# Gates broadcast through device memory, and a router bias added by VectorE

### What does this kernel compute?

```python
m_lat = jnp.split((s_lat @ mod_w[l] + mod_b[l])[:, None, :], 6, axis=-1)
u = modulate(rmsnorm(h, norm_mix[l]), m_lat[0], m_lat[1])
y, _ = even_mixer(u, ...)           # layer 0: gated linear attention and long convolution
y = shortconv_mixer(u, ...)         # layer 1
h = h + m_lat[2] * y
v = modulate(rmsnorm(h, norm_ffn[l]), m_lat[3], m_lat[4])
f = hier_moe(v, rt_w_grp[l], rt_b_grp[l], rt_w_exp[l], rt_b_exp[l], ...)
h = h + m_lat[5] * f
# in hier_moe
lg = xt @ w_grp + b_grp             # 4 groups
le = xt @ w_exp + b_exp             # 32 experts; top group, then its top two experts
```

### Which lines change?

The gates go from `mod` to device memory and come back broadcast over the partitions, issued by GpSimd; the matmuls and copies are gone. The first layer's are written and read at the first attention head, the second layer's read once the first layer's expert rows are added. The bias is loaded on all partitions, and VectorE adds it where it copied the logits. In the second layer's routing six spare matmuls, until now only in the first layer's, stand in the place of the gate parts.

```diff
-        b_router = sb("b_router", [1, NG + NE])
+        b_router = sb("b_router", [P, NG + NE])
...
+        gate_rows = nc.dram_tensor("gate_rows", (2 * DEPTH, D), F32, kind="Internal").ap()
...
-                pool.dma_start(b_router[0:1, 0:NG], a["rt_b_grp"][l:l + 1]).then_inc(small_in, 16)
-                pool.dma_start(b_router[0:1, NG:], a["rt_b_exp"][l:l + 1]).then_inc(small_in, 16)
+                if l:
+                    pool.wait_ge(pos_mm, l * (TT + 1))
+                pool.dma_start(b_router[:, 0:NG], a["rt_b_grp"][l].partition_broadcast(P)).then_inc(small_in, 16)
+                pool.dma_start(b_router[:, NG:], a["rt_b_exp"][l].partition_broadcast(P)).then_inc(small_in, 16)
...
+            def gates_out():
+                pool.wait_ge(m_ready, NSEC)
+                for l in range(DEPTH):
+                    for g in range(2):
+                        pool.dma_start(gate_rows[2 * l + g].rearrange("(p j) -> p j", j=KC), mod[:, l, 3 * g + 2])\
+                            .then_inc(gate_out, 16)
+                pool.wait_ge(gate_out, 16 * 2 * DEPTH)
+
+            def gates_in(l):
+                for g in range(2):
+                    pool.dma_start(gates[:, g], gate_rows[2 * l + g].partition_broadcast(P)).then_inc(gate_in, 16)
...
                     pool.wait_ge(m_used, 2 * NSEC)
+                    gates_out()
+                    gates_in(0)
...
                     router_in(l + 1)
+                    pool.wait_ge(ov_left, 5 * (l + 1))
+                    pool.wait_ge(cy_used, TT * (l + 1))
+                    gates_in(l + 1)
...
-            def gate_part(l, g, half):
-                for j in range(KC):
-                    ins = nc.tensor.matmul(bank(gate_bank(l, g, half))[:, j::KC],
-                                           mod[:, l, 3 * g + 2, j:j + 1].to_broadcast([P, P]),
-                                           ident[:, half * 64:(half + 1) * 64], start=True, stop=True)
-                ins.then_inc(mod_bc, 1)
...
-                    if t % 2:
-                        if t == 1:
-                            pe.wait_ge(butterfly, 16)
-                        gate_part(0, t // 4, t // 2 % 2)
...
                     if kt == 1:
-                        pe.wait_ge(mod_gate, 4)
+                        pe.wait_ge(butterfly, 16)
...
-                        nc.tensor.matmul(lg, VTT[:, i % 2, j * P:(j + 1) * P], w_router[:, j], start=j == 0, stop=False)
-                    nc.tensor.matmul(lg, cst[0:1, K_ONE:K_ONE + P], b_router[0:1], start=False, stop=True)\
-                        .then_inc(lg_mm, 1)
+                        ins = nc.tensor.matmul(lg, VTT[:, i % 2, j * P:(j + 1) * P], w_router[:, j],
+                                               start=j == 0, stop=j == KC - 1)
+                    ins.then_inc(lg_mm, 1)
...
-                if l:
-                    pe.wait_ge(h_ready, 4 * TT)
-                    gate_part(1, 1, 0)
-                    gate_part(1, 1, 1)
                 table_of_rows(TT - 2)
-                if l == 0:
-                    spare(6, 2)
+                spare(6, 2)
...
                 pe.wait_ge(ov_left, 5)
-                gate_part(1, 0, 0)
-                gate_part(1, 0, 1)
...
-                pe.wait_ge(mod_gate, 6)
...
-                V.tensor_copy(gates[:, g, half * 512:(half + 1) * 512], bank(gate_bank(l, g, half)))\
-                    .then_inc(mod_gate, 1)
...
+                dve.wait_ge(gate_in, 32 * (l + 1))
+                dve.wait_ge(small_in, SMALL0 + 64 * l)
...
-                    link(V.tensor_copy(LG[:, i], bank(6)[:, 0:NG + NE]))
+                    link(V.tensor_tensor(LG[:, i], bank(6)[:, 0:NG + NE], b_router[:], ALU.add))
...
-                if l:
-                    gate_row(1, 1, 0)
-                    gate_row(1, 1, 1)
...
-                    if i in (3, 4):
-                        gate_row(1, 0, i - 3)
```

More of the change, by code:

```diff
@@ L272, in build @@
         mod_T = sem("mod_T")
-        mod_bc = sem("mod_bc")
         m_full = [sem(f"m_full{n}") for n in range(3)]
@@ L277, in build @@
         m_ready = sem("m_ready")
-        mod_gate = sem("mod_gate")
+        gate_out = sem("gate_out")
+        gate_in = sem("gate_in")
         mod_ready = sem("mod_ready")
@@ L443, in ds_place @@
             return bank(b)[:, (c // 2 % 4) * P:(c // 2 % 4 + 1) * P]
-        def gate_bank(l, g, half):
-            return ((4, 5, 6, 7), (2, 4, 0, 1))[l][2 * g + half]
         def slab(n, *dims):
@@ L2069, in _ @@
                 V.tensor_tensor(HSUM[:, t], HSUM[:, t], WIN[:, t], ALU.mult).then_inc(filt_win, 1)
-                if t % 2:
-                    gate_row(0, t // 4, t // 2 % 2)
             for g in range(2):
```

### What did one profiled run look like?

One profiled execution on the slowest core, in us unless ns is written; L12 is line 12 of the kernel. 1 busy time (PEld: TensorE's weight loads), 2 busy tenths in 40 slices (PEclk: granted clock), 3 DMA queues, 4 the chain that ended last, 5 costly groups with the idle time before them and its releaser, 6 DMA issues. The chain is left out here.

```text
span 2624.4 us, 33130 instructions
## 1 busy us (share of the span) xinstructions
PE 2447.1 (93%) x14399; PEld 1106.3 (42%) x14400; DVE 1019.1 (39%) x2030; ACT 332.5 (13%) x648; POOL 152.8 (6%) x171
## 2 busy tenths in 40 slices
PE   5999999969999999999999799999999999999991
PEld 3455445444555633333333544444556333333331
DVE  2687377736856522222221411010564222222214
ACT  2210333321011100000000410000111000000001
POOL 2000000001000000000000000000000000000000
PEclk8999999986999999999999899999998999999996
DMA  9476000110120699999997701010006999999975
GB/s 335 178 253 223 17 24 25 41 73 32 64 83 30 266 348 399 404 400 396 399 401 309 232 24 48 24 56 32 24 33 252 342 405 399 402 403 406 404 298 234
DMA packets 198669, 572.06 MB, mean 218 GB/s; under 512 B 14815, under 2 KB 51879, under 8 KB 163320
## 3 DMA queue, kind: packets, MB, share of 16 engines
q1 hardware_dynamic: 181128, 526.48, 53.1%
q0 software_dynamic: 17312, 43.16, 4.2%
q10 hardware_dynamic: 80, 0.26, 0.0%
HBM read 548.61 MB, written 38.01 MB: 224 GB/s over the span
## 5 line engine op out<-in xcount | busy, mean ns | idle before, releaser
L1619 PE MATMUL ps<-arena 128*32 128x512 f32 x6144 | 678.7, 594 | 8.0 <-DMA arena<-in_ex_w_dram 7.5
L1619 PEld LDWEIGHTS ps<-arena 128*32 128x32 f32 x6144 | 194.9, 110 | 423.4 <-issue 422.2
L1645 PE MATMUL ps<-arena 128*32 128x512 f32 x3072 | 340.5, 595 | 4.7 <-DMA arena<-in_ex_w_dram 4.5
L1723 PE MATMUL ps<-arena 128*128 128x512 f32 x768 | 333.4, 596 | 4.5 <-ACT arena L1014 3.1
L2328 DVE TENSOR_SCALAR arena<-ps,gain_x,mod 128x128 f32<-128x128 f32 x384 | 126.9, 403 | 369.9 <-PE ps L1604 369.9
L1484 PE MATMUL ps<-arena 128*128 128x512 f32 x512 | 226.5, 597 | 2.9 <-DVE arena L2129 1.6
L1723 PEld LDWEIGHTS ps<-arena 128*128 128x128 f32 x768 | 146.7, 191 | 188.6 <-issue 188.6
L1645 PEld LDWEIGHTS ps<-arena 128*32 128x32 f32 x3072 | 106.4, 110 | 229.3 <-issue 229.3
L2360 DVE SCALAR_TENSOR_TENSOR arena<-ps,arena,gates 128x512 f32<-128x512 f32 x96 | 72.1, 751 | 256.4 <-PE ps L1645 256.4
L1295 PE MATMUL ps<-arena 128*128 128x512 f32 x384 | 167.3, 594 | 0.7 <-issue 0.7
L2336 DVE TENSOR_TENSOR arena<-arena,ps 128x512 f32<-128x512 f32 x48 | 52.8, 1099 | 241.3 <-PE ps L1619 241.3
(11 more groups left out here) (287 smaller groups left out, 2085.4 us busy)
## 6 DMA issues: line engine op xcount, KB each, us to landing
arena<-in_ex_w_dram SPq DMA_DIRECT2D x384, 1024.0 KB, 11.8
arena<-in_mod_w_dram SPq DMA_DIRECT2D x24, 2048.0 KB, 8.8
arena<-expert_rows SPq DMA_DIRECT2D x16, 1024.0 KB, 8.5
arena<-in_od_w_in_dram SPq DMA_DIRECT2D x24, 512.0 KB, 6.4
arena<-in_x_dram SPq DMA_DIRECT2D x2, 4096.0 KB, 15.1
normed_rows<-arena POOLq DMA_DIRECT2D x16, 512.0 KB, 2.9
arena<-in_ev_w_in_dram SPq DMA_DIRECT2D x3, 2048.0 KB, 13.1
arena<-in_ev_w_in_dram SPq DMA_DIRECT2D x12, 512.0 KB, 4.2
```

The costliest lines, as they stand in the source:

```text
L1619: ins = nc.tensor.matmul(bank(2 + m)[c:c + n], x[:, j, c:c + n], w_slot(e % 2, m, KC, FE)[:, j], start=j == 0, stop=j == KC - 1)
L1645: ins = nc.tensor.matmul(bank(5 + half)[c:c + n], HT[:, j * P + c:j * P + c + n], w_slot(e % 2, 2, FC, D)[:, j, half * 512:(half + 1) * 51 ...
L1723: ins = nc.tensor.matmul(bank(2 * k + half), slab(L1_IN + c, 3, KC, P)[:, k, j], u_part(half, j), start=j == 0, stop=j == KC - 1)
```

### How long did it take before?

| | |
|---|---|
| time, median of 3 | 2633.41 us (2621.76 to 2635.13) |
| span of the profiled execution | 2624.4 us |
| TensorE busy | 2447.1 us (93%) |
| VectorE busy | 1019.1 us (39%) |
| GpSimd busy | 152.8 us (6%) |

### Did it help?

New time over old: 0.9921, so faster.

The changed kernel takes 2599.93 us (median of 4, 2597.93 to 2604.72) where the kernel before takes 2628.26 us (median of 4, 2621.76 to 2635.13). The ratio on record is 0.9921 with a 95% interval from 0.9896 to 0.9945: faster by 0.79%, which is 20.8 us of the 2633.41 us that the prediction counts from. It is not the quotient of these two medians, which is 0.9892. The four launches of the kernel before lie 13.4 us apart, and against the median of 15 later launches of it, 2622.23 us, the changed kernel's median is 0.9915. The profiled execution took 2601.88 us.

A forecast was written before the change was run, and what follows sets the result against it. TensorE, busy 93% of the span and strictly in order, was taken to bound the kernel. Terms of 10.5, 4.8, 1.2 and 1 us summed to 17.5 us: 2615 us, from 2633.41, with a range of 2601 to 2626 us.

The forecast's parts named there:

- Gates between the filter matmuls: Filter stage: three of four gate groups leave TensorE's path, 3.6 us each, the fourth already hides; 10.5 us counted.
- The hidden fourth: Filter stage: last gate group, 636.94 to about 640.5 us, hides behind VectorE's last window product until 640.85 us; worth nothing.
- TensorE sets the pace afterwards: Filter stage without gates: a pair of tiles needs 7.2 us of TensorE against about 6.8 us of VectorE.
- Router's bias: Routing: each bias matmul delays the next by 0.34 us; 16 of them give 4.8 us, VectorE's add costs nothing more.
- Between the layers: VectorE sets the pace there; two gate copies of about 0.6 us each leave its chain: 1.2 us.
- End of the second layer's routing: Gate group makes room for six spare matmuls, two copies go; 1 us, since experts' weights may then be waited for.
- A clock that falls for lack of filler: Transform start or second layer's projection: some 30 us of matmuls take twice as long, giving 2646 us; chance of slower 0.05.
- The transfers: About 1 MB per layer in idle DMA stretches; layer 0's delay key copies at 253 us, first used at 311 us.

### Why was the prediction right, and where its terms were off?

The main cause is the one predicted: gate matmuls were taken out of TensorE's ordered queue, above all between the filter matmuls. The filter stage fell from 42.5 to 30.7 us, nearly half of the 24.4 us between the two profiled spans. With these gate matmuls alone put back (64 rows of the trace, 32 matmuls of the program) it took 42.1 us and the ratio rose from 0.9921 to 0.9960; with VectorE's four copies alone put back it took 30.8 us and the ratio was 0.9925.

- **Gates between the filter matmuls: right, mis-sized.** It was predicted that three of four groups come off the path and that the fourth hides behind VectorE's last window product, together 10.5 us; it was 11.8 us. The hidden fourth is seen as the 3.90 us for which TensorE now waits ahead of the transform. The term was taken as the distance from a gate group to the next filter matmul, 3.6 us. The period tells more: a pair of tiles with gates took 10.75 us, a pair alone 6.83 us, and three times the difference of 3.92 us is 11.8 us. In both kernels TensorE ran this stage at a granted clock of 0.50, so these are prices at 1.2 GHz; no run shows what a group would cost there at 2.4 GHz.
- **TensorE sets the pace afterwards: right, at that clock.** The four copies that were put back did not lengthen the stage.
- **Router's bias: right, mis-sized.** 4.8 us were counted, 0.34 us a tile, from the bias matmul to the next one. A tile's period fell from 17.74 to 17.29 us, 0.45 us, and came back to 17.74 us with the bias matmul put back. That kernel's routing loops were 3.4 and 2.9 us longer, and its ratio 0.9943: some 6 us. VectorE's add takes 0.22 us in the median, the copy before it 0.21 us.
- **Between the layers: the chain was shortened as predicted, but no gain is seen.** 1.2 us were expected from two copies that leave VectorE's chain, on the ground that VectorE sets the pace there. From its first add for the second tile to its scaling of the fifth tile, which releases TensorE's last turn ahead of the projection, VectorE took 19.6 us before, 18.8 us after, and 18.7 to 18.8 us in the four kernels of the experiments, each the changed kernel with one piece put back elsewhere and with the same code here: 0.8 us less. But from the last expert matmul to the first projection matmul it took 38.6 us before and 38.7 us after, and 37.8 to 39.8 us in those four. The step that failed is that VectorE's own work alone sets the pace: its chain starts only when the second tile's expert rows have landed. VectorE in the kernel before, then in the changed one:

```profile
1475.26 1.23 DVE L2413 TENSOR_TENSOR arena<-arena 128x1024 f32<-128x1024 f32 x1 [1.52 <-DMA arena<-expert_rows]
...
1494.84 1.35 DVE L2428 TENSOR_SCALAR arena<-arena,rstd 128x1024 f32<-128x1024 f32 x1
```

```profile
1458.15 1.23 DVE L2390 TENSOR_TENSOR arena<-arena 128x1024 f32<-128x1024 f32 x1 [2.77 <-DMA arena<-expert_rows]
...
1476.94 1.37 DVE L2405 TENSOR_SCALAR arena<-arena,rstd 128x1024 f32<-128x1024 f32 x1
```

  These rows were waited for 1.52 us before and 2.77 us now, and the second tile's add came 15.1 and 16.2 us after the start of the last expert matmul, 15.3 to 17.3 us in the four other kernels with the same code. The wait stands ahead of the place of the two copies, so the shorter chain did not make it longer; whether anything else of the change did, no run shows.
- **End of the second layer's routing: right way, too small.** 1 us was counted for a gate group that makes room for spare matmuls and for two copies that go. It was 4.3 us in the two traces, 3.1 us of which came back with the gate matmuls alone put in place of the spare ones. What the term left out is the clock behind the group: of the 3.1 us, 1.3 us are the longer gate group itself, and 1.8 us are eight rows of spare matmuls behind it, which took 3.76 us at a granted clock of 0.50 and 1.97 us after the change. With the gate matmuls TensorE stayed at 1.2 GHz for 17.1 us in the kernel before and 13.7 us with them put back, and with the spares for 6.8 to 10.2 us in four kernels. The wait that came instead was 1.30 us for the gathered rows, not for weights.
- **A clock that falls for lack of filler: little, and not in every trace.** The feared loss was 30 us. Behind the new wait of 3.90 us the stretch from the first transform matmul to the output projection took 95.5 us instead of 94.3 us, and 94.5 to 95.4 us in the experiments, with that wait or without it. In the second layer's projection the clock did fall in the changed kernel's trace, TensorE:

```profile
1462.23 1.97 PE L1709 MATMUL ps<-constants,arena 128*128 128x128 f32 x8 [5.21 <-DVE arena L2405]
...
1480.65 8.80 PE L1715 MATMUL ps<-arena 128*128 128x512 f32 x16 [1.19 <-ACT arena L1031]
```

  Without the gate matmuls TensorE stood still for 5.21 us and the granted clock of the next 5 us was 0.50; in the first group of 16 rows of projection matmuls it was 0.81. That group took 8.80 us; in the kernel before, at a clock of 1.00, it took 7.11 us. But in the four kernels with the same code there it took 7.10, 7.10, 7.11 and 10.16 us, after waits of 5.6 to 6.4 us. So the predicted mechanism is seen, it cost this group 0 to 3 us, and the wait alone does not decide whether it comes.
- **The transfers: no cost seen, as predicted.** Writing one gate landed in 2.4 to 3.3 us, a broadcast of 512 KB in 4.3 to 6.7 us. The first key copy started at 263.0 us instead of 253.3 us, but from the first projection matmul to the filter stage the kernel took 537.0 us before and 535.5 us after.

In the two traces the filter stage, the two routing loops (3.0 and 4.5 us, of which some 1.6 us are the last logits of the kernel before at the lower clock) and the routing's end add up to 23.6 of the 24.4 us, where the prediction had summed 17.5 us: three terms were too small, and one gave nothing. Differences of up to 3 us either way remain where both kernels do the same work: the first layer's experts took 555.0 and 552.0 us, but 547.4 to 551.6 us in the four experiments, so nothing there is put down to the change. By launches, putting the bias matmul, the filter stage's gate matmuls and the routing end's gate matmuls back one at a time costs 5.8, 10.2 and 5.2 us (ratios 0.9943, 0.9960 and 0.9941), together 21.2 us, against 20.7 us (0.0079 of 2622.23) for the change as a whole. Each ratio is known to 0.0016 to 0.0025 either way, which is 4 to 7 us, so that the sum comes out so near is in part chance; of the three, only the filter stage's difference is clear of the noise by launches, and the other two rest on the stages of the traces. The forecast of 2615 us is a ratio of 0.9930, inside the measured interval, and against the 2633.41 us that it counted from, the measured ratio gives 2612.6 us. The median of 2599.93 us itself lies 1.1 us below the low end of the range.

### What carries over to other kernels?

Small matmuls that only move data cost at least their full length where TensorE's queue is the chain: price them by the period of the loop with and without them (3.92 us a group here, 0.45 us a tile), not by their own rows, and look at which of them hide behind another engine's last result. A copy beside them may be free even where its engine is nearly full, as four were here. Removing work from an engine's chain gains nothing where the chain's start waits for a transfer that scatters by more, as between the layers here. What stands in a hole ahead of a dependent chain can also change the clock that this chain runs at (eight equal rows took 3.76 or 1.97 us), so read the granted clock behind the hole before choosing the filler, and in more than one trace: behind one hole the same code took 7.10 to 10.16 us.

### What was not expected of the hardware?

With the gate matmuls put back into the filter stage, TensorE was busy for 40.00 of 40.00 us, and the granted clock was 0.50, that is 1.2 GHz, throughout. In the changed kernel, with filter matmuls alone, the clock was 0.50 from 600 to 627 us as well; in the kernels before and after the change it came back to 1.00 only under the transform's matmuls. At the end of the second layer's routing, with the gate matmuls put back, it stayed at 0.50 under the last third of them and the small matmuls and spares behind (8.00 of 8.00 us busy), while under the spares in their place it came back. The Trainium skill ("TensorE: Matmul & The Clock Gate", Part 1, "What's actually happening") says that the throttled clock is the default and that activity of the array releases it. The spares and the transform's matmuls here agree with that; under the filter and gate matmuls the clock stayed at the lower level all the same, and no run here shows why.
